# Order of splits, low parts and evictions from the heads to the first up tile, and the place of the own x block in the transfer queue

### What is the reference?

```python
h = rms_norm(x, ln_mix_g)                                  # x: (1, 1024, 1024)
q, k, v, u, gate_logits = split(h @ w_in)                  # w_in: (1024, 6144)
# per head: softmax map 1 - lam * softmax map 2, T5 bias, chunk-causal mask
o = rms_norm(diff_attention(q, k, v, rel_bias_table, lam), subln_g, 1e-5) * (1 - lambda_init)
y_attn = o @ w_proj_attn
y_pool = multiscale_pool(u, w_pool_grp, pool_scale) @ w_proj_pool   # causal windows 2, 4, 8, 16
g_attn, g_pool = split(sigmoid(gate_logits))
x = x + (g_attn * y_attn + g_pool * y_pool) @ w_out
h = rms_norm(x, ln_mlp_g)
x = x + square(relu(h @ w_mlp_up)) @ w_mlp_down            # 1024 -> 4096 -> 1024
return rms_norm(x, ln_final_g)
```

### What was edited?

Three of the four parts of the list (heads, merge, MLP) get another order, and OWN_AHEAD goes from 84 to 80. Most moves are of `w`, `e.` and `l.` steps against each other. TensorE's own order changes in a few places: `lin.q.2` goes ahead of `PT.0`, `V.2.5` behind `AV.3`, and `lin.pa.1` ahead of `pre.lin.pa.2`, where units change their order with it. No instruction is added or removed.

```diff
--- before.py
+++ after.py
@@ -102,33 +102,33 @@
     l.tp.q.0 w e.lin.map.2 dots tp.map.0 w lambda lin.map.3
 """
 ATTENTION = """
-    S.0 w e.lin.map.3 e.S.0 e.tp.map.0 exp.0.1 exp.0.0 l.tp.map.0 K.1.0 e.K.1.0 l.K.1.0 tp.map.1 diff.0 K.1.1 e.tp.map.1 e.K.1.1 w PT.0
-    e.PT.0 lin.q.2 l.PT.0 w l.K.1.1 e.lin.q.2 l.tp.map.1 w w lin.q.3 e.lin.q.3 AV.0 w e.AV.0 sq.0 tp.q.1 S.1 e.S.1 e.tp.q.1 exp.1.1
-    K.2.0 e.K.2.0 exp.1.0 l.tp.q.1 l.K.2.0 K.2.1 diff.1 e.K.2.1 w l.K.2.1 PT.1 e.PT.1 lin.gp.0 w l.PT.1 e.lin.gp.0 lin.gp.1 w w w AV.1
-    e.lin.gp.1 S.2 e.AV.1 e.S.2 sq.1 exp.2.1 K.3.0 e.K.3.0 K.3.1 l.K.3.0 exp.2.0 diff.2 w e.K.3.1 PT.2 e.PT.2 l.PT.2 l.K.3.1 V.2.0
-    e.V.2.0 V.2.1 l.V.2.0 e.V.2.1 AV.2 l.V.2.1 V.2.2 e.V.2.2 l.V.2.2 e.AV.2 sq.2 S.3 K.4.0 e.S.3 exp.3.1 exp.3.0 diff.3 e.K.4.0 K.4.1
-    PT.3 w l.K.4.0 e.K.4.1 l.K.4.1 e.PT.3 V.2.3 l.PT.3 e.V.2.3 l.V.2.3 V.2.4 e.V.2.4 V.2.5 AV.3 e.AV.3 l.V.2.4 sq.3 S.4 e.S.4 e.V.2.5
-    exp.4.1 l.V.2.5 exp.4.0 diff.4 K.5.0 e.K.5.0 l.K.5.0 K.5.1 PT.4 e.K.5.1 e.PT.4 l.K.5.1 w V.2.6 e.V.2.6 l.V.2.6 w V.2.7 e.V.2.7
-    l.V.2.7 V.3.0 l.PT.4 e.V.3.0 S.5 V.3.1 e.V.3.1 l.V.3.0 AV.4 e.AV.4 sq.4 w l.V.3.1 e.S.5 exp.5.1 K.6.0 K.6.1 exp.5.0 e.K.6.0 diff.5
-    e.K.6.1 PT.5 w e.PT.5 l.PT.5 l.K.6.0 w lin.gp.2 e.lin.gp.2 w lin.gp.3 e.lin.gp.3 w l.K.6.1 V.3.2 AV.5 e.V.3.2 l.V.3.2 V.3.3 e.V.3.3
-    e.AV.5 S.6 e.S.6 exp.6.1 K.7.0 exp.6.0 l.V.3.3 e.K.7.0 lin.ga.0 sq.5 gates.gp diff.6 w w w e.lin.ga.0 l.K.7.0 K.7.1 w e.K.7.1 PT.6
-    e.PT.6 l.PT.6 l.K.7.1 V.3.4 e.V.3.4 l.V.3.4 o_norm.0.4 V.3.5 e.V.3.5 V.3.6 l.V.3.5 e.V.3.6 l.V.3.6 V.3.7 w e.V.3.7 AV.6 l.V.3.7 w
-    e.AV.6 sq.6 S.7 lin.ga.1 e.S.7 w exp.7.1 e.lin.ga.1 w exp.7.0 diff.7 w lin.ga.2 e.lin.ga.2 lin.ga.3 w PT.7 w w tp.o.0 e.lin.ga.3
-    e.PT.7 lin.pp.0 l.PT.7 w w e.tp.o.0 w gates.ga e.lin.pp.0 l.tp.o.0 w AV.7 e.AV.7 lin.pp.1 e.lin.pp.1 w lin.pp.2 o_norm.4.7 sq.7
-    e.lin.pp.2
+    S.0 w e.lin.map.3 e.S.0 e.tp.map.0 exp.0.1 exp.0.0 K.1.0 l.tp.map.0 e.K.1.0 tp.map.1 l.K.1.0 diff.0 K.1.1 e.tp.map.1 e.K.1.1 w
+    lin.q.2 PT.0 e.PT.0 l.PT.0 w l.K.1.1 e.lin.q.2 l.tp.map.1 w w lin.q.3 e.lin.q.3 AV.0 w e.AV.0 sq.0 tp.q.1 S.1 e.S.1 e.tp.q.1
+    exp.1.1 K.2.0 exp.1.0 e.K.2.0 l.tp.q.1 l.K.2.0 K.2.1 diff.1 e.K.2.1 w l.K.2.1 PT.1 e.PT.1 lin.gp.0 w l.PT.1 w lin.gp.1 e.lin.gp.0 w
+    w AV.1 e.lin.gp.1 S.2 e.AV.1 e.S.2 exp.2.1 sq.1 K.3.0 e.K.3.0 K.3.1 l.K.3.0 exp.2.0 diff.2 w e.K.3.1 PT.2 e.PT.2 l.K.3.1 V.2.0
+    e.V.2.0 l.PT.2 V.2.1 l.V.2.0 e.V.2.1 AV.2 l.V.2.1 V.2.2 e.V.2.2 l.V.2.2 e.AV.2 sq.2 S.3 K.4.0 e.S.3 exp.3.1 exp.3.0 diff.3 e.K.4.0
+    K.4.1 w PT.3 l.K.4.0 e.K.4.1 l.K.4.1 e.PT.3 V.2.3 l.PT.3 e.V.2.3 l.V.2.3 V.2.4 e.V.2.4 AV.3 V.2.5 e.AV.3 l.V.2.4 sq.3 S.4 e.S.4
+    e.V.2.5 exp.4.1 l.V.2.5 exp.4.0 diff.4 K.5.0 e.K.5.0 l.K.5.0 K.5.1 PT.4 e.K.5.1 e.PT.4 l.K.5.1 w V.2.6 e.V.2.6 l.V.2.6 w V.2.7
+    e.V.2.7 l.V.2.7 V.3.0 l.PT.4 S.5 w e.V.3.0 V.3.1 e.V.3.1 l.V.3.0 AV.4 e.AV.4 l.V.3.1 e.S.5 exp.5.1 K.6.0 K.6.1 exp.5.0 e.K.6.0
+    diff.5 sq.4 l.K.6.0 PT.5 e.PT.5 e.K.6.1 l.PT.5 w lin.gp.2 w e.lin.gp.2 w lin.gp.3 e.lin.gp.3 w l.K.6.1 V.3.2 AV.5 S.6 e.V.3.2
+    l.V.3.2 V.3.3 e.V.3.3 e.AV.5 e.S.6 exp.6.1 K.7.0 exp.6.0 sq.5 l.V.3.3 lin.ga.0 e.K.7.0 gates.gp diff.6 w e.lin.ga.0 w w l.K.7.0
+    K.7.1 w e.K.7.1 PT.6 e.PT.6 l.PT.6 l.K.7.1 V.3.4 e.V.3.4 l.V.3.4 o_norm.0.4 V.3.5 e.V.3.5 V.3.6 l.V.3.5 e.V.3.6 l.V.3.6 V.3.7 w
+    e.V.3.7 AV.6 l.V.3.7 w e.AV.6 S.7 sq.6 lin.ga.1 e.S.7 w exp.7.1 e.lin.ga.1 w exp.7.0 diff.7 w lin.ga.2 e.lin.ga.2 lin.ga.3 w PT.7 w
+    tp.o.0 e.lin.ga.3 e.PT.7 w lin.pp.0 l.PT.7 w w e.tp.o.0 w l.tp.o.0 gates.ga e.lin.pp.0 w w AV.7 lin.pp.1 e.lin.pp.1 e.AV.7 w
+    o_norm.4.7 sq.7
 """
 MERGE = """
-    o_norm.7.8 w w lin.pp.3 w e.lin.pp.3 tp.o.1 e.tp.o.1 l.tp.o.1 w w pre.lin.pa.0 pre.lin.pa.1 w lin.pa.0 w pre.lin.pa.2 pre.lin.pa.3
-    w w e.lin.pa.0 lin.pa.1 e.lin.pa.1 lin.pa.2 w e.lin.pa.2 tp.m.0 w lin.pa.3 e.tp.m.0 l.tp.m.0 pre.lin.out.0 e.lin.pa.3 w w tp.m.1
-    pre.lin.out.1 pre.lin.out.2 e.tp.m.1 l.tp.m.1 w lin.out.0 lin.out.1 w w e.lin.out.0 e.lin.out.1 tp.h2.0 w w e.tp.h2.0 l.tp.h2.0
-    lin.out.2 lin.out.3 w w e.lin.out.2 e.lin.out.3
+    o_norm.7.8 lin.pp.2 w lin.pp.3 e.lin.pp.2 tp.o.1 w e.lin.pp.3 pre.lin.pa.0 e.tp.o.1 w l.tp.o.1 w pre.lin.pa.1 lin.pa.0 lin.pa.1 w
+    pre.lin.pa.2 w e.lin.pa.0 w w pre.lin.pa.3 lin.pa.2 e.lin.pa.1 w tp.m.0 lin.pa.3 pre.lin.out.0 w e.tp.m.0 l.tp.m.0 e.lin.pa.2
+    tp.m.1 pre.lin.out.1 e.lin.pa.3 w w pre.lin.out.2 e.tp.m.1 lin.out.0 l.tp.m.1 w w w lin.out.1 tp.h2.0 e.lin.out.0 e.lin.out.1 w w
+    e.tp.h2.0 l.tp.h2.0 lin.out.2 w lin.out.3 w e.lin.out.2 e.lin.out.3 w w
 """
 MLP = """
-    pre.up.0 w w w tp.h2.1 e.tp.h2.1 l.tp.h2.1 rms2 w pre.up.1 w pre.up.2 w w up.0 w w up.1 up.2 e.up.0 e.up.1 w w w w tp.hid.0
-    e.tp.hid.0 tp.hid.1 l.tp.hid.0 e.up.2 w w up.3 w e.up.3 e.tp.hid.1 l.tp.hid.1 w w w w down.0 w w w up.4 w down.1 w w e.up.4 w w w
-    tp.hid.2 e.tp.hid.2 l.tp.hid.2 w w w w w up.5 w e.up.5 w tp.hid.3 down.2 e.tp.hid.3 tp.hid.4 e.tp.hid.4 w l.tp.hid.3 l.tp.hid.4 w w
-    up.6 tp.hid.5 w e.up.6 w w up.7 e.up.7 w w w w w down.3 e.tp.hid.5 w l.tp.hid.5 w tp.hid.6 e.tp.hid.6 l.tp.hid.6 w w down.4 w w w
-    down.5 w tp.hid.7 e.tp.hid.7 l.tp.hid.7 w w down.6 down.7
+    pre.up.0 tp.h2.1 e.tp.h2.1 l.tp.h2.1 rms2 w w w pre.up.1 pre.up.2 w w up.0 w up.1 w up.2 e.up.0 e.up.1 w w w w tp.hid.0 e.tp.hid.0
+    tp.hid.1 l.tp.hid.0 e.up.2 w w up.3 w e.up.3 e.tp.hid.1 l.tp.hid.1 w w w w down.0 w w w up.4 w down.1 w w w w tp.hid.2 e.tp.hid.2 w
+    l.tp.hid.2 w w w up.5 w w e.up.4 w w e.up.5 tp.hid.3 down.2 e.tp.hid.3 tp.hid.4 e.tp.hid.4 w l.tp.hid.3 l.tp.hid.4 w w up.6 w
+    e.up.6 w w up.7 tp.hid.5 e.up.7 w w w w w down.3 e.tp.hid.5 w l.tp.hid.5 w tp.hid.6 e.tp.hid.6 l.tp.hid.6 w w down.4 w w w down.5
+    tp.hid.7 e.tp.hid.7 w l.tp.hid.7 w w down.6 down.7
 """
 
 
@@ -146,7 +146,7 @@
 POOL_SCALE_AHEAD = 16
 FUTURE_AHEAD = 17
 NEAR_AHEAD = (17, 28, 33, 38, 40, 41, 44, 49)
-OWN_AHEAD = 84
+OWN_AHEAD = 80
 FINAL_AHEAD = 126
 X_AHEAD = (2, 2, 4, 4, 4, 4, 4, 4)
 
```

### Where does the old version spend its time?

The page is one execution under the profiler, slowest core; times in us unless marked ns, Lnnn a source line. Parts: engine busy times, 40 slices in busy tenths (PEclk is TensorE's granted clock), DMA queues, the critical chain, the costliest instruction groups (busy, mean ns, idle before and its releaser), DMA issues.

```text
span 421.5 us, 6232 instructions; the slowest of 8 cores (418.9 to 421.5 us)
## 1 busy us (share of the span) xinstructions
PE 401.8 (95%) x2416; PEld 351.7 (83%) x2416; DVE 301.0 (71%) x417; ACT 254.6 (60%) x369; POOL 3.0 (1%) x11
## 2 busy tenths in 40 slices
PE   3999999999999999999999999999978999999994
PEld 2878888978989897989989889998977788888883
DVE  2568898997868445444367356799986889796983
ACT  3575772883727323333245364899656899696862
POOL 1000001000000000000000000000000000000000
PEclk9999999999999999999999999999999999999998
DMA  6999865890808011101306821699999999999941
GB/s 174 324 336 336 260 201 149 260 292 15 248 10 236 25 52 62 62 0 51 112 0 203 257 102 50 189 288 318 344 323 337 307 329 346 331 308 266 339 169 50
DMA packets 25869, 84.96 MB, mean 202 GB/s; under 512 B 3408, under 2 KB 5072, under 8 KB 25840
## 3 DMA queue, kind: packets, MB, share of 16 engines
q1 hardware_dynamic: 25568, 84.45, 63.6%
q0 software_dynamic: 128, 0.10, 0.2%
q10 hardware_dynamic: 144, 0.01, 0.0%
HBM read 83.98 MB, written 0.57 MB: 201 GB/s over the span
## 4 chain that ended last, share of the span: by engine, by line
PE 76%; DMA 8%; DVE 6%; ACT 5%; issue 2%; SPq 2%; ACTq 0%; DVEq 0%
PE lin_ps L1184 21%; PE lin_ps L1173 11%; PE s_ps L1290 9%; PE lin_ps L1210 8%; DMA x_own<-in_x 5%; PE s_ps L1267 5%; PE lin_ps L1267 4%; DMA x_tok<-in_x 3%; PE s_ps L1114 3%; PE s_ps L1231 3%; DVE w_lo L850 3%; PE tp_ps L1254 2%; PE lin_ps L1114 2%; ACT w_hi L703 1%; PE s_ps L1080 1%
## 5 line engine op out<-in xcount | busy, mean ns | idle before, releaser
L850 DVE TENSOR_TENSOR w_lo<-w_raw,w_hi 128x1024 fp32r<-128x1024 f32 (+1 forms) x74 | 87.6, 1214 | 26.7 <-ACT w_hi L703 26.4
L703 ACT ACTIVATE w_hi<-w_raw 128x1024 fp32r<-128x1024 f32 (+1 forms) x74 | 75.1, 1050 | 14.8 <-PE lin_ps L1184 6.7
L1184 PE MATMUL lin_ps<-h_lo,w_hi 128*128 128x512 f32 x128 | 50.9, 398 | 0.0
L1184 PE MATMUL lin_ps<-h_hi,w_lo 128*128 128x512 f32 x128 | 50.0, 390 | 0.0
L1184 PE MATMUL lin_ps<-h_hi,w_hi 128*128 128x512 f32 x128 | 49.9, 390 | 0.0
L1173 PE MATMUL lin_ps<-w_lo,h_hi 128*128 128x256 f32 x128 | 37.0, 289 | 0.0
L1173 PE MATMUL lin_ps<-w_hi,h_hi 128*128 128x256 f32 x128 | 36.2, 283 | 0.0
L1173 PE MATMUL lin_ps<-w_hi,h_lo 128*128 128x256 f32 x128 | 36.2, 283 | 0.0
L765 ACT ACTIVATE k_hi<-k_raw 128x512 fp32r<-128x512 f32 x16 | 10.1, 630 | 39.9 <-DVE k_raw L945 39.9
L1184 PEld LDWEIGHTS lin_ps<-h_lo,w_hi 128*128 128x128 f32 x128 | 24.0, 188 | 6.9 <-issue 1.4
L1184 PEld LDWEIGHTS lin_ps<-h_hi,w_lo 128*128 128x128 f32 x128 | 24.0, 188 | 5.1
(11 more groups left out here) (329 smaller groups left out, 1021.2 us busy)
## 6 DMA issues: line engine op xcount, KB each, us to landing
w_raw<-in_weights SPq DMA_DIRECT2D x78, 512.0 KB, 6.5
w_raw_val<-in_weights SPq DMA_DIRECT2D x16, 512.0 KB, 18.5
w_raw_map<-in_weights SPq DMA_DIRECT2D x13, 512.0 KB, 19.0
w_raw_own<-in_weights SPq DMA_DIRECT2D x9, 512.0 KB, 19.3
x_tok<-in_x SPq DMA_DIRECT2D x8, 512.0 KB, 18.6
x_raw<-in_x_t SPq DMA_DIRECT2D x7, 512.0 KB, 13.7
w_raw_end<-in_weights SPq DMA_DIRECT2D x6, 512.0 KB, 19.0
scale_bc<-in_weights SPq DMA_DIRECT2D x3, 512.0 KB, 18.8
```

Of the source, the lines that this page charges most:

```text
L703: act.activation(unit(u, 0)[:, c], raw_unit(u)[:, c], ACT.Copy).then_inc(w_hi_ready, 1)
L850: dve.tensor_tensor(unit(u, 1)[:, c], raw_unit(u)[:, c], f32(unit(u, 0))[:, c], ALU.subtract).then_inc(w_lo_ready, 1)
L1184: ins = pe.matmul(lin_bank(item), unit(units[0], w)[:, cols(k, P)], h_t[x][:, k, cols(half, HALF)], start=(k, w, x) == (0, 0, 1), stop=(k, ...
```

### How long did it take before?

| | |
|---|---|
| time, median of 3 runs | 423.9 us (423.67 to 470.99) |
| profiled execution | 423.25 us, span 421.5 us |
| TensorE busy | 401.8 us (95%) |
| VectorE busy | 301.0 us (71%) |
| ScalarE busy | 254.6 us (60%) |
| HBM read | 83.98 MB, 201 GB/s over the span |
| spans of the cores | 418.9 to 421.5 us |

### What happened to the run time?

Change in run time: -0.41%.

The changed kernel takes 422.21 us (median of 15 runs, 421.12 to 424.37), the kernel before, timed beside it, 424.13 us (median of 15). The ratio is 0.9959, 95% interval 0.9944 to 0.9974: a gain of 1.7 us, with 1.1 to 2.4 us as the interval. The profiled execution took 421.12 us, with a span of 419.3 us, against 423.25 us and 421.5 us. The ratios, here and in the experiments, leave out executions in which some cores ran on a lowered clock: 2 of 15 of the kernel before (470.99 and 471.98 us) and none of the changed kernel here, and in the experiments 5 of 22 of the kernel before, 8 of 13 with the order alone and 1 of 4 with the block four units later.

What follows compares the result with a forecast made beforehand. The prediction took TensorE to bound the kernel, busy for 401.8 of 421.5 us. It summed 423.9 - 2.2 (x block) - 0.5 (order) = 421.2 us, with 418.8 to 424.0 us as the range.

Steps and rivals of the forecast that it cites:

- The transfer's step: Own block of x, four 512 KB transfers fewer ahead: lands about 6 us sooner, near 311 us in place of 317.16 us.
- The displaced units: Four units now behind the x block: 1.55 us later without harm; the last, into o_tok, landed near 316, split at 328.38 us.
- The failed step: First add of the x block into x_mid: VectorE's 2.16 us of idle time go, 2.2 us gained.
- The order: Splits spread more evenly around the transposes: 0.5 us of the 1.7 us wait at the attention projection, nothing among the heads.
- The rival: Later head 7 eviction delays the heads' second transposes some 2 us, moved low parts open gaps: 425.5 us; no separate chance given.

### Why was the prediction right in direction and about a microsecond too large?

**The cause.** Each core's own block of x, which the first residual add (into x_mid) needs, landed late, and VectorE and TensorE stood idle for it. Moving only its place in the transfer queue, from ahead of unit 84 to ahead of unit 80, took that idle time of VectorE from 1.5 us, the mean of the eight cores, to nothing on each, and the kernel to 0.9964 (0.9949 to 0.9979) of its time, 1.5 us; both parts of the change together gave 0.9959 (0.9944 to 0.9974), 1.7 us; the new order with the block left in its old place gave 0.9998 (0.9967 to 1.0028). With the block moved four units later instead, the kernel took 1.021 of its time. The main part of the gain is the transfer.

**The transfer's step held.** The forecast was that with four 512 KB transfers fewer ahead, at 1.55 us each, the block would land near 311 us in place of 317.1 us. It landed at 310.8 us in the slowest core. Counted from VectorE's subtraction of head 7's two maps, the mean of the cores is 35.0 us after the change and 41.6 us before it: 6.6 us sooner. The Trainium skill, "DMA: Bandwidth & Descriptors", section "Queues, rings and completion order", says that each DMA engine consumes the descriptors of a ring in ring order. The landing times agree: four places earlier made it 6.6 us sooner, four places later 5.5 us later, and four transfers at 1.55 us are 6.2 us. The prediction had the last pool projection, for which the block must wait, end near 294 us; TensorE was done with it near 292 us, and in the changed kernel near 293 us, and the block was issued at 293.15 us.

**The displaced units cost nothing.** It was argued that the four units behind the block would be 1.55 us later and could bear it. After the change the last of them, into the buffer o_tok, was split at 329.23 us, and from 290 to 345 us ScalarE and VectorE wait for no transfer on any core. Nor did the queue run dry while SyncE waited 1.1 us for the last pool projection: from 297 to 317 us it moved 336 GB/s against 337 GB/s.

**The failed step: the size of the wait.** The prediction took 2.2 us off the time because VectorE had idled for 2.16 us for the block. That row belongs to one core. In the other seven the idle time was 0.7 to 2.4 us, and the mean of the eight is 1.52 us; with the block alone moved the time fell by 1.5 us. For its own core the row was right: from head 7's subtraction to the last residual add that core took 140.9 us, and with the block alone moved every core takes 138.8 to 139.0 us, 2.1 us less; but the mean of the cores falls by 1.5 us only, from 140.3 to 138.8 us. The wait depends on when the block lands in each core, and the slowest core of one launch is a poor sample of it. 2.2 us is the mis-sized term; 1.5 us is what it measured. That the time follows the mean of the cores here is argued from this agreement and not shown by a run of its own.

**An effect that the prediction left out.** Around the wait for the block TensorE's clock fell in some cores. In the kernel before, TensorE of core 3 waited 2.8 us at the transposes of x_mid, which follow the first add. Busy time by stretch in that core; the column after the five engines is the granted clock:

```profile
312.00:316.00 4.00, 2.66 (x23) 2.45 (x21) 2.11 (x2) 0.94 (x1) 0.00 (x0) 1.00 0.96 336
316.00:320.00 4.00, 2.58 (x12) 2.58 (x13) 1.74 (x3) 2.87 (x7) 0.00 (x0) 0.59 1.00 332
320.00:324.00 4.00, 4.00 (x33) 3.91 (x32) 4.00 (x8) 2.97 (x6) 0.00 (x0) 0.98 1.01 301
```

Its clock stood at 0.59 in the mean of 316 to 320 us; that of core 4 at 0.73, with a wait of 2.2 us, while core 7 stayed at 1.00 with 2.5 us. In the changed kernel TensorE waits 0.5 us there on every core. What the low clock cost beside the wait is little: from head 7 to the last add, core 3 took 2.4 us longer than the cores with the block alone moved (141.2 against 138.8 us), which is the 2.4 us that its VectorE idled; core 4 took 2.2 us longer, with 1.9 us idle. The Trainium skill, "TensorE: Matmul & The Clock Gate", Part 1, describes two levels, 1.2 GHz when idle and 2.4 GHz when busy. The rows agree with it: with the block four units later, and waits of 6.5 to 8.3 us, the granted clock stood at 0.50, which is 1.2 GHz, and it returned to 1.00.

**The order.** It was given 0.5 us at the low part of the normed heads and nothing elsewhere. That wait fell by 0.9 us, from 1.7 to 0.8 us, on every core. With the block already moved, the new order brings the first add 0.4 us earlier (39.7 against 40.1 us after head 7's subtraction) and the last add 0.9 us earlier (137.9 against 138.8 us). Part of what it wins behind the first add is the low part of h2's second half, ready 1.1 us earlier because fewer splits stand ahead of it, of which TensorE gets 0.3 us; with one split put back there the time stayed at 0.9959. The times can't tell the order from zero: with the block moved, they were 0.9964 without the new order and 0.9959 with it, 0.2 us apart, and each is uncertain by 0.6 us. So the size of this term stays open between nothing and about 0.9 us. Beside the three moves of TensorE's steps that the section on the change names, there are two more: `S.6` goes ahead of `V.3.2`, and `up.7` ahead of `tp.hid.5`. None of the five was tested alone.

**The rival.** The feared loss, a later eviction of head 7 that delays the second transposes of the heads by 2 us, didn't come. In the slowest core of each kernel the eviction is 1.5 us later, counted from head 7's subtraction (14.2 in place of 12.6 us), but TensorE has two pool projections to do in between, so the transposes are only 0.4 us later (17.5 in place of 17.1 us), and the wait behind them became shorter. From head 0 to head 7 the mean moved by 0.1 us.

**What stays open.** By the means of the profiled executions the change shortens the part behind head 7 by 2.4 us, while the measured gain is 1.7 us (1.1 to 2.4 us). The time goes by the slowest of eight cores, whose starts of head 7 differ by 2 us and more, so a mean over cores isn't the time. The spans of all cores in all timings behind the ratios, 8 to each timing, have a mean of 420.6 us in the kernel before, 420.4 us with the order alone, 419.4 us with the block alone moved and 419.0 us with both. They give the transfer 1.2 us and the order 0.2 to 0.4 us, the same ranking as the times; why the order's 0.9 us behind head 7 doesn't show in them in full stays open.

### What carries over to other kernels?

In a saturated queue that is issued in order, a small load that one add needs is late by everything ahead of it. Here, moving it past four weight units cost nothing, as no engine came to wait for these units, and it paid more of the measured gain than the new order of three parts of the list. Read such a wait on every core before pricing it: here the row of the slowest core, 2.16 us, was 1.4 times the mean of 1.52 us. And a reordering that makes an engine ready earlier for a transfer still on its way doesn't bring the add earlier, so move the transfer first.

### What did the runs show of the hardware?

- TensorE's waits of 2.2 and 2.8 us went with a granted clock of 0.73 and 0.59 in the four microseconds around their end on two of eight cores, though on another core 2.5 us did not lower it. With waits of 6.5 to 8.3 us, the lowest stretch of four microseconds stood at 0.50 to 0.55 on all eight cores, and on each of them the clock was still low when TensorE was busy again.
- The same transfer, of the same size and in the same place of the queue, landed between 314.5 and 317.1 us on the eight cores of one execution; counted from head 7's subtraction on each core, 40.8 to 42.5 us later.
- In that full queue one 512 KB load took 20.0 to 21.3 us from its issue to its landing. SyncE's issue of it took 3.3 us in the slowest core of the kernel before, and 0.33 us in that of the changed kernel, right after SyncE had stood for 1.1 us.
